# Mean by a two-part reduced-precision product, and deviation factors spread through DRAM, in the Conformer group of a hybrid encoder

**Profile.** The page is one execution under the profiler, slowest core; times in us unless marked ns, Lnnn a source line. Parts: engine busy times, 40 slices in busy tenths (PEclk is TensorE's granted clock), DMA queues, the critical chain, the costliest instruction groups (busy, mean ns, idle before and its releaser), DMA issues.

```text
span 2186.2 us, 28612 instructions
## 1 busy us (share of the span) xinstructions
PE 2149.8 (98%) x11170; PEld 1812.6 (83%) x11170; DVE 1578.5 (72%) x1930; ACT 979.7 (45%) x1731; POOL 612.7 (28%) x344
## 2 busy tenths in 40 slices
PE   8999999999999999999999999999999999999998
PEld 7888887888888888788888888878888888887887
DVE  5499887865449988786455998788654699878853
ACT  4333425863333333586342343268533334337841
POOL 2122333441122223353011222325311222333520
PEclk9999999999999999999999999999999999999999
DMA  5111121033211112104311111201521111120122
GB/s 185 39 39 44 39 82 49 20 133 135 68 39 45 48 49 73 39 21 169 107 58 49 39 44 59 73 30 32 178 96 58 39 41 52 58 63 30 40 73 97
DMA packets 61860, 143.72 MB, mean 66 GB/s; under 512 B 25856, under 2 KB 26368, under 8 KB 61728
## 3 DMA queue, kind: packets, MB, share of 16 engines
q1 hardware_dynamic: 61728, 141.90, 19.8%
HBM read 123.97 MB, written 17.91 MB: 65 GB/s over the span
## 4 chain that ended last, share of the span: by engine, by line
PE 89%; DVE 4%; ACT 3%; DMA 1%; issue 1%; POOL 1%; SPq 0%; DVEq 0%; ACTq 0%
PE ps L572 48%; PE ps L845 15%; PE ps L793 6%; PE ps L808 4%; PE ps L829 4%; PE ps L651 2%; PE ps L677 2%; PE ps L665 2%; DVE accC L1486 2%; PE ps L293 1%; PE ps L770 1%; DMA reciprocal_sums<-brc 1%; PE ps L726 1%; ACT PTb L1268 1%; ACT Pb L1260 1%
## 5 line engine op out<-in xcount | busy, mean ns | idle before, releaser
L572 PE MATMUL ps<-hT,stat 128*128 128x512 f32 x4416 | 1051.7, 392 | 0.8 <-DVE Qst L1405 0.8
L572 PEld LDWEIGHTS ps<-hT,stat 128*128 128x128 f32 x4416 | 817.6, 188 | 164.4 <-issue 2.9
L921 POOL TENSOR_TENSOR stat<-raw,stat 128x1024 fp32r<-128x1024 f32 x92 | 245.1, 2664 | 824.0 <-ACT stat L1093 824.0
L1486 DVE SCALAR_TENSOR_TENSOR accC<-uC,parT,accC 128x1024 f32<-128x1024 f32 x240 | 424.6, 1806 | 2.6
L845 PE MATMUL ps<-woR,catR 128*128 128x512 f32 x1488 | 342.5, 390 | 0.0
L845 PEld LDWEIGHTS ps<-woR,catR 128*128 128x128 f32 x1488 | 277.9, 188 | 56.9
L1667 DVE TENSOR_REDUCE bnb<-ps 128x1 f32<-128x1024 f32 x128 | 156.7, 1224 | 63.2 <-PE ps L793 62.4
L1405 DVE TENSOR_TENSOR PTb<-ps,PTb 128x512 fp32r<-128x512 f32 x256 | 163.8, 681 | 17.5 <-ACT PTb L1268 16.6
L1268 ACT ACTIVATE PTb<-ps 128x512 fp32r<-128x512 f32 x256 | 139.0, 595 | 78.4 <-PE ps L808 76.3
L829 PE MATMUL ps<-PTb,Vb 128*128 128x256 f32 x1024 | 151.4, 292 | 0.0
L1260 ACT ACTIVATE Pb<-ps,bnb 128x1024 f32<-128x1024 f32 x128 | 143.4, 1120 | 14.9 <-DVE bnb L1667 14.7
(11 more groups left out here) (207 smaller groups left out, 2820.6 us busy)
## 6 DMA issues: line engine op xcount, KB each, us to landing
raw<-w_in SPq DMA_DIRECT2D x100, 512.0 KB, 3.6
y<-xs SPq DMA_DIRECT2D x31, 512.0 KB, 2.7
raw<-w_out SPq DMA_DIRECT2D x24, 512.0 KB, 3.6
xs<-x SPq DMA_DIRECT2D x16, 512.0 KB, 3.6
xs<-y SPq DMA_DIRECT2D x16, 512.0 KB, 3.6
xd<-x SPq DMA_DIRECT2D x8, 512.0 KB, 10.0
ropeT<-rope SPq DMA_DIRECT2D x4, 1024.0 KB, 6.0
rbc<-latent_factors SPq DMA_DIRECT2D x8, 512.0 KB, 5.2
```

What stands on the lines that cost most here:

```text
L572: last = mm(ps[:, 2 * (c % 2) + h, cols], w[:, a, k, :], hT[:, h, b, k, cols], start=(k == 0 and (a, b) == (0, 0)), stop=(k == KD - 1 and ...
L921: pool.tensor_tensor(dst[:, 1], src, dst[:, 0].bitcast(F32), ALU.subtract).then_inc(q["wlo"], 1)
L1486: last_tap[j] = conv.add(stt(accC[:, j, :], uC[:, j, t:t + T], w, accC[:, j, :], ALU.mult, ALU.add))
```

**Timings so far.**

| what | value |
|---|---|
| median of three runs | 2188.6 us (2188.33 to 2188.67) |
| the profiled execution's time | 2188.0 us |
| its span | 2186.2 us |
| PE busy | 2149.8 us (98%) |
| DVE busy | 1578.5 us (72%) |
| chain that ended last | PE 89%, DVE 4%, ACT 3%, DMA 1% |
| L572 projections, 128x512, fp32r | 4416 matmuls, 1051.7 us busy |
| L703 mean, 128x512, plain f32 | 16 matmuls in four passes, 7.5 us busy |
| L589 spreading transposes, 128x128 | 32 in four passes, 4.1 us busy |
| L907 GpSimd's power that makes the deviation factors | 1.661 us each, once per pass |

**Task.**

```python
def _layernorm(x, g, b):
    xf = x.astype(jnp.float32)
    mu = jnp.mean(xf, axis=-1, keepdims=True)
    xc = xf - mu
    y = xc * lax.rsqrt(jnp.mean(xc * xc, axis=-1, keepdims=True) + EPS)
    return (y * g.astype(jnp.float32) + b.astype(jnp.float32)).astype(x.dtype)

def _conformer_conv_mixer(va, vb, w_dw, b_dw, ln_g, ln_b, w_pw):
    u = va * jax.nn.sigmoid(vb)
    u = _depthwise_conv(u, w_dw, b_dw)
    u = jax.nn.silu(_layernorm(u, ln_g, ln_b))
    return u @ w_pw
```

**Change tried.** The mean's products take the column sum in two fp32r parts: ScalarE rounds it, VectorE subtracts to get the rest, and TensorE multiplies both by a column of 1/256. The spreading transposes are gone. The sync engine stores the factors to DRAM and loads them back broadcast to 128 partitions, into rsB, from which VectorE multiplies. GpSimd forms the factors ahead of its split of w_q instead of after it.

```diff
         rawV = at("rawV", [P, T], F32, r_x + 8 * K)
+        rsB = at("rsB", [P, T], F32, r_x + 12 * K)
         Ko = at("Ko", [P, 2, T], F32R, r_x)
...
         uC = at("uC", [P, 2, UP], F32, r_u)
+        uR = at("uR", [P, 2, UP], F32R, r_u)
         cHi = at("cHi", [P, 2, T], F32R, r_u)
...
         crs = sm("crs", NT)
+        avg = sm("avg", 2, F32R)
         bvar = sm("bvar", 2 * NT)
...
         lat_dram = nc.dram_tensor("latent_factors", (PASSES, 2, T), F32, kind="Internal")
+        dev_dram = nc.dram_tensor("deviation_factors", (PASSES, T), F32, kind="Internal")
         rec_dram = nc.dram_tensor("reciprocal_sums", (PASSES, HS, T), F32, kind="Internal")
...
                  "ch_done": len(C), "ln_ok": 3, "th_ok": len(TH), "th_used": len(TH),
-                 "conv_ok": 2, "msum_ok": 1, "st_cp": 3, "xsum_ok": 1, "xc_ok": 2, "xsq_ok": 2, "cvar_ok": 1, "crs_ok": 1, "y_ok": 2,
+                 "conv_ok": 2, "msum_ok": 1, "st_cp": 2, "xsum_ok": 1, "xc_ok": 2, "xsq_ok": 2, "cvar_ok": 1, "crs_ok": 1, "y_ok": 2,
+                 "sum_hi": 1, "sum_lo": 1, "dev_st": 16, "dev_ld": 16,
                  "chi_ok": 2, "clo_ok": 2, "st_b": 1, "bsq_ok": 5, "bsum_ok": 2, "bstat_ok": 1, "brs_ok": 2,
...
                                              ).then_inc(q[f"lat_ld{j}"], 16)
+                        if name == "w_kv":
+                            sp.wait_ge(*got("crs_ok", 1))
+                            sp.dma_start(dev_dram.ap()[p].rearrange("(u t) -> t u", t=P), crs[:, :],
+                                         allow_slow_non_contiguous=True).then_inc(q["dev_st"], 16)
+                            sp.wait_ge(*got("dev_st", 16))
+                            sp.wait_ge(*got("kr_ok", 1))
+                            sp.dma_start(rsB[:, :], dev_dram.ap()[p:p + 1, :].broadcast_to([P, T])).then_inc(q["dev_ld"], 16)
                         if p == 0 and name == CHUNKS[RAWS + 1]:
...
-                    def spread(dst, src):
-
-                        for n in range(NT):
-                            last = tr(dst[:, n * P:(n + 1) * P], src[:, n:n + 1].broadcast_to([P, P]),
-                                      ident[:, :])
-                        return last
-
                     bank45 = ps[:, 4:6, :].rearrange("p b n -> p (b n)")
...
-                            pe.wait_ge(*got("msum_ok", 1))
-                            for h in range(2):
-                                last = mm(ps[:, 4 + h, :], ones[:, 0:1].broadcast_to([P, P]),
-                                          uC[:, 0, h * HALF:(h + 1) * HALF], start=True, stop=True)
+                            pe.wait_ge(*got("sum_lo", 1))
+                            for part in (1, 0):
+                                for h in range(2):
+                                    last = mm(ps[:, 4 + h, :], avg[:, 0:1].broadcast_to([P, P]), uR[:, part, h * HALF:(h + 1) * HALF],
+                                              start=(part == 1), stop=(part == 0))
                             last.then_inc(q["st_cp"], 1)
...
                             column_sums(4, 0, uC[:, 0, 0:T]).then_inc(q["st_cp"], 1)
-                        if name == "bg1":
-                            pe.wait_ge(*got("crs_ok", 1))
-                            spread(bank45, crs).then_inc(q["st_cp"], 1)
                         project(name, halves, range(5, 7))
...
                     for name in RAW[PRE:POS["w_kv"]]:
+                        if name == "w_q":
+                            pool.wait_ge(*got("cvar_ok", 1))
+                            rsqrt(crs[:, :], cvar[:, :], q["crs_ok"])
                         split_lo(name)
...
                             pool.tensor_scalar(rsq[:, :], brs2[:, :, 0], B_SCALE, None, ALU.mult).then_inc(q["brs_ok"], 1)
-                    pool.wait_ge(*got("cvar_ok", 1))
-                    rsqrt(crs[:, :], cvar[:, :], q["crs_ok"])
                     split_lo("w_kv")
...
                             d_hi(u)
+                        if CHUNKS[c] == "dg0":
+                            act.wait_ge(*got("msum_ok", 1))
+                            act.activation(uR[:, 1, 0:T], uC[:, 0, 0:T], ACT.Copy).then_inc(q["sum_hi"], 1)
                         if CHUNKS[c] == "dg1":
...
+                dve.memset(avg[:, :].bitcast(F32), 1.0 / GW)
                 dve.memset(pick[0:HD, 0:1], 1.0 / QR)
...
                             tt(uC[:, 0, 0:T], accC[:, 0, :], accC[:, 1, :], ALU.add).then_inc(q["msum_ok"], 1)
+                            dve.wait_ge(*got("msum_ok", 1))
+                            dve.wait_ge(*got("sum_hi", 1))
+                            minus(uR[:, 0, 0:T], uC[:, 0, 0:T], uR[:, 1, 0:T]).then_inc(q["sum_lo"], 1)
                         if CHUNKS[c] == "dg1":
...
                             for j in range(2):
-                                stt(accC[:, j, :], bank45, -1.0 / GW, accC[:, j, :], ALU.mult, ALU.add
+                                stt(accC[:, j, :], bank45, -1.0, accC[:, j, :], ALU.mult, ALU.add
                                     ).then_inc(q["xc_ok"], 1)
...
                             latent_lo(2)
-                            dve.wait_ge(*got("st_cp", 3))
+                            dve.wait_ge(*got("dev_ld", 16))
                             for j in range(2):
-                                own.add(tt(accC[:, j, :], accC[:, j, :], bank45, ALU.mult))
+                                own.add(tt(accC[:, j, :], accC[:, j, :], rsB[:, :], ALU.mult))
                             for j in range(2):
...
                                 ts(accC[:, j, :], accC[:, j, :], parT[:, P_LG + j:P_LG + j + 1],
```

**Outcome.** The edit cost 1.7% of the run time.

The changed kernel takes 2224.9 us (four runs, 2222.5 to 2226.6) against 2188.6 us: a ratio of 1.0166, 95% interval 1.0153 to 1.0179, which is 36.3 us slower. The profiled execution has a span of 2220.7 us against 2186.2 us.

What follows compares the result with a forecast made beforehand. TensorE is busy 98% of the span, but VectorE's order bounds the end of the projections; its delay of about 3.6 us per pass, 14.5 us in four, on 2188.6 us gives 2203 us, range 2194 to 2210.

Steps and rivals of the forecast that it cites:

- The direction and the place: Slower, chance 0.86, because VectorE gets the factors late and so starts the gate of bg1 late.
- The lateness: The gate of bg1 starts near 344.4 instead of 340.77: about 3.6 us more per pass, 14.5 us in four.
- The power that makes the factors: After the variance at 324.13, it takes 1.66 us, so the store can be issued at about 326.0.
- Store and load: The store lands in 9.3 us, the broadcast load in 5.2 us, so the factors land near 340.5.
- the two multiplications by the factors: On VectorE before scale and offset and the gate of bg1: 2.35 us once the factors have landed.
- The mean's saving: Plain f32 products of 1.88 us become some 0.95 us; the saving becomes TensorE's wait for the squares' addition, ending at 321.66.
- The added rounding and subtraction: The new mean's extra work on ScalarE and VectorE falls into their idle time.
- TensorE's 1.95 us less per pass: Cheaper mean and removed transposes save TensorE 7.8 us in all, but its earlier end of bg1 gives nothing back.

**Why the prediction was wrong.**

The direction and the place were right, the size was not: 2203 us forecast, 2224.9 us measured, above the range's end at 2210.

**Main cause.** The trip through DRAM makes the deviation factors late, and with them, in VectorE's list, the gate of bg1: the multiplication that frees the PSUM pair for the next ten products, rope_sw. The gate comes 6.2 to 7.8 us later in each pass, and TensorE, idle meanwhile, comes back at half clock. With the trip alone the kernel took 1.0156 of its time before (34.1 us more); with the trip taken out of the changed kernel it took 0.9997.

**The lateness was mis-sized.** The prediction said that the gate of bg1 would slip by 3.6 us a pass, 14.5 us in four. Counted from the mean's start it slipped by 6.2, 7.4, 7.8 and 7.0 us in the traced execution, 28.4 us in all. In the first pass it came at 346.76 instead of the forecast 344.4, and three terms made this difference of 2.4 us. The power that makes the factors took 2.59 us instead of 1.66, so the store went out 0.6 us later than forecast. Store and load took 15.0 us instead of 14.5 (15.0 to 16.2 us over the passes); the forecast took the store from one of 9.3 us, where the kernel before has another of this shape at 11.3 us. And the two multiplications by the factors took 3.76 us instead of 2.35. The last is a collision, as GpSimd's row of the changed kernel shows:

```profile
340.84 2.33 POOL L948 TENSOR_TENSOR Ke<-rawB,Ke 32x1024 fp32r<-32x1024 f32 x1 [6.14 <-ACT Ke L1235]
```

It runs until 343.17, 1.5 us into the multiplications, which are 1.4 us too long. With the factors' work moved behind the rotary products nothing of GpSimd ran beside it, and VectorE's row of that kernel is back at 2.35 us:

```profile
347.06 2.35 DVE L1645 TENSOR_TENSOR accC<-accC,rsB 128x1024 f32<-128x1024 f32 x2
```

In the changed kernel's second and third pass the multiplications took 4.50 and 4.20 us beside the same GpSimd instruction. In the fourth they were all but over when it began, and took 2.36 us; it then ran beside the scale and offset, which took 3.65 us instead of 1.52:

```profile
1991.90 3.65 DVE L1628 TENSOR_SCALAR accC<-accC,parT 128x1024 f32<-128x1024 f32 x2
1991.95 2.33 POOL L948 TENSOR_TENSOR Ke<-rawB,Ke 32x1024 fp32r<-32x1024 f32 x1 [6.15 <-ACT Ke L1235]
```

How much of the slip would go without the collision wasn't tried.

The Trainium skill's page "SBUF — State Buffer", section "Who interferes with whom", says that a VectorE instruction with two SBUF inputs contends with a GpSimd instruction that reads SBUF, and that the port pair they share is an exclusive lock, where the order of issue decides which of them blocks. By that rule, the trace agrees: in the first pass the multiplications, which began later, were 1.4 us too long for an overlap of 1.5 us.

**A term was missing: TensorE's clock.** The prediction carried VectorE's delay through to the end and took TensorE's products at their old durations. In the changed kernel TensorE stood idle for 4.8 to 7.2 us before the ten products of rope_sw, the granted clock fell from 1.00 to 0.50 in that time, and these took 4.5 to 4.6 us instead of 2.4. VectorE then waited 2.2 to 2.3 us for them. With the wait filled by 24 products that nobody reads, the ratio fell from 1.0166 to 1.0110, which is 12.3 us (8 to 17 by the intervals). In the traced executions 8.7 us of it lie behind the gate, and these are the clock's. The gate still slipped by 26.6 us in four passes of that kernel, so the lateness is the larger part of the loss.

The Trainium skill's page "TensorE: Matmul & The Clock Gate", section "Part 1: The HAM clock gate (the "warmup" mystery)", gives two levels, 1.2 and 2.4 GHz, and says that idling gates the clock down and activity releases it. By that rule, the trace agrees: one-microsecond stretches of the kernel with the new mean alone show 0.50 and 1.00, with values between them only where the clock changes.

**The mean's saving was lost, as forecast, but not for free.** The prediction said that the 0.9 us which the new mean saves on TensorE would become a wait for VectorE's addition of the squares. They did, 0.78 us of them, but the clock fell after that wait too. Alone, the new mean made the kernel 1.0023 of its time before, 5.0 us slower; with the wait filled by four products, 1.0004. In the full change that fall came in three passes of four, and in these the gate of bg1 came 7.0 to 7.8 us late, with the trip alone 6.1 to 6.2 us. What it adds to the whole isn't measured: the two parts alone sum to 39.1 us, together they cost 36.3 us, and the intervals don't tell the difference from noise.

**What held.** The added rounding and subtraction fell into idle time, the factors came by the DMA's time and not by TensorE's, and TensorE's 1.95 us less per pass gave nothing back.

**What to carry to other kernels.**

Before replacing TensorE work by a trip through DRAM, sum the whole line from the last input to the landed data (here 2.6 + 8.9 + 6.1 us against 1.03 us of transposes), and ask which engine's list stands still behind it. A wait on TensorE costs more than its length when the clock falls in it, so price the products after it at half clock. An instruction that moves meets other company: price it by what will run beside it, as two multiplications here took 3.8 to 4.5 us beside GpSimd and 2.4 us without it. TensorE time saved just ahead of another engine's result is no gain; here it even cost time, until useless products filled it.

**What the runs showed of the hardware.**

After a wait of only 0.78 us and sixteen products of one column the granted clock fell to 0.50 for about 3 us, in all four passes of the kernel with the new mean alone. Without the wait the same sixteen products left the clock at 1.00. In the changed kernel the fall came in three passes of four, so identical code met it or not.

GpSimd's power that makes the deviation factors, 128x8 elements, took 2.58 us in the changed kernel, after an idle stretch, and 1.66 us in the kernel before, right behind another instruction of GpSimd. The idling alone doesn't explain it: a power of the same size for group B, right behind another one, took 2.66 us in the kernel before, though with elements that lie two apart (first row). VectorE was working on operands in SBUF beside that one, and beside the long power of the changed kernel (second row). Which of these sets the length wasn't tried.

```profile
289.13 2.66 POOL L907 TENSOR_TENSOR brs<-bvar,expo 128x8 f32<-128x8 f32 x1
...
323.85 2.46 DVE L1413 TENSOR_TENSOR qlR<-rawB,qlR 128x1024 fp32r<-128x1024 f32 x2
```
